# High and low sample rows as one stationary tile in the token-major products of a hybrid decoder layer

## The chip, the cores and the metric

One core of one Trainium2 chip runs one inference step of one decoder layer. The metric is the device time of one execution in microseconds (us). Engines are named as the profile names them: PE (TensorE), DVE (VectorE), ACT (ScalarE), POOL (GpSimd), SP (SyncE).

## What is computed

All arithmetic is float32. There are 512 prompt tokens and 32 sample tokens (8 sequences of 4), each of width 1024. The layer normalizes x, multiplies it by one wide input matrix, and feeds the slices to two heads: NSA (compressed, selected and windowed attention) and HGRN2 (a gated recurrence). An output product, cross attention and a SwiGLU feed-forward follow.

```python
IN = split_proj(rmsnorm(x, norm_mix), w_in)   # q, gates, k/v of cmp, sel, win, hq, hf, hi, hg
x = x + concat([rmsnorm(o_nsa), o_hg]) @ w_out
x = x + cross_attn(rmsnorm(x), mk, mv, ca_wq, ca_wo)
x = x + swiglu(rmsnorm(x), ffn_w_gate, ffn_w_up, ffn_w_down)
```

Seven 256-column chunks of w_in are computed token-major here (tokens on the output's partitions): cmp, sel, win, q0, q1 for NSA and hi0, hi1, the values of HGRN2. The outputs are, besides y, the new keys, values and states.

## The kernel before

**Split products.** Every large product is made in three passes of a rounded float32 type: weights high by rows high, weights high by rows low, weights low by rows high (`passes`, line 687). ACT writes the high half of each weight half-chunk (`split_to`, L1673, the copy at L1680). DVE or POOL writes the low half by a subtraction (`SplitsLo`, L626). Both halves have two slots, used in turn, and a slot comes free when PE is done with the half before the last. DVE makes the low halves up to q1, POOL most of the later ones. The rows are the raw input high and low (RXH, RXL) for cmp and the normalized rows (OPH, OPL) for the others, each 128 partitions by 8 contraction tiles by 544 tokens, the 32 samples last.

**Token-major chunk** (`token_major`, L689). A chunk has two halves of 4 contraction tiles. In each half PE does 4 prompt tiles x 4 x 3 matmuls with a 128-wide stationary tile of rows and 256 moving weight columns (L707). Then it does the sample block: 4 x 3 matmuls with a 32-wide stationary tile (L717) into a ring slot of its own. The ring has three PSUM slots, used in the order written out in `plan`; an item waits until the item three before it was evacuated. ACT evacuates the prompt and the sample results (L1724 to L1758). DVE then rotates the keys and, after q1, the queries (L2269, L2279); PE transposes them (L842, L859). POOL's queue meanwhile holds memsets, the page gathers (L2952) behind the end of cmp's samples, and the stores of keys and values.

**Values of HGRN2** (`values_product`, L1216). hi0 and hi1 are made the same way, in 20 steps per half-pair spread between the level scores. Their sample block (L1240) goes to a held PSUM accumulator whose two 256-column parts (for hi0 and hi1) share a bank, so PE waits for `values_in` 1 (L1237) before it starts the second. The level scores are eight rounds: PE multiplies keys by queries (L1213) into a ring item A, and DVE then widens both in place for the next level (L2621, L2622), takes the scores under a mask (L2644) and forms the next totals (L2615). PE waits for the widening before the next level. The order on PE is: hi1 13 steps, level 4, hi1 13 steps, level 5, hi1 to its end, level 6, product hg m=0, level 7, product hg m=1, and so on (L1248 to L1290). The 17th step of hi1 is the first one of a sample block, so it stands behind level 4.

**Who reads the values.** ACT copies the held sample values of both chunks to `hi` (L1968) and signals `values_in` each time. POOL waits for `values_in` 2 (L3055), builds two diagonal tiles from them (`values_diag`, L3032) and then makes the low halves of hg(0,1), hg(1,0), hg(1,1) and wout (L3058). It made that of hg(0,0) before, and the window stores in between.

```python
lo.upto(splits[("hg", 0, 0)])          # POOL, L3026
...
pool.wait_ge(sem("values_in"), 2)      # L3055
values_diag(0)
values_diag(1)
lo.upto(splits[("wout", 0, 1)])
```

Of the kernel before, what the change touches and what calls it, by code (L numbers as in the profile page):

```python
# [9 lines left out]
ALU = mybir.AluOpType  # L10
# [6 lines left out]
KT = DM // P  # L17
# [313 lines left out]
def build(nc, a, out, cat):  # L331
    ring, hold, chunk_last, chunks, splits, split_free, raws, units = plan()
    ctx = ExitStack()
    with ctx:
# [70 lines left out]


        gateT = XKA[:, 0:TOK]
        kcT = take("nsa", 9 * NCB).rearrange("p (b n) -> p b n", b=9)
        vc = take("nsa", 9 * GW).rearrange("p (b n) -> p b n", b=9)
        w2 = take("nsa", 2 * HD).rearrange("p (k n) -> p k n", k=2)  # L410
# [39 lines left out]
        Sst = take("hg", HH * QT * HK).rearrange("p (h c n) -> p h c n", h=HH, c=QT)  # L450
        S0 = take("hg", HH * 1024).rearrange("p (h n) -> p h n", h=HH)
        SQN = take("hg", 2 * 1024)
        Vbd = SQN.rearrange("p (s n) -> p s n", s=2)
        osmp, orow = hsc[0:NSMP, 0:NSAW], SQN[0:NSMP, 3 * SEQ:4 * SEQ]

# [21 lines left out]
        def rounded(name, at, n):  # L477
# [12 lines left out]
        CRH, CRL = [rounded(n, base["arena"] + 4 * at, KT * TOK).rearrange("p (k t) -> p k t", k=KT)  # L490
                    for n, at in (("crossed_hi_rows", 4096), ("crossed_lo_rows", ARENA - KT * TOK - 4))]
        MNH, MNL = [rounded(n, base["arena"] + 4 * at, 2048).rearrange("p (k n) -> p k n", k=KT)
                    for n, at in (("mem_hi", hi_at), ("mem_lo", lo_at))]
# [89 lines left out]
        def values_smp(n):  # L583

            return HOLD[0:NSMP, 512 + n * 256:768 + n * 256]

# [71 lines left out]
        def _(pe):  # L658
# [28 lines left out]
            passes = ((0, 0), (0, 1), (1, 0))  # L687

            def token_major(name, keys):  # L689

                ps = [None, None]
                rows = (RXH, RXL) if name == "cmp" else (OPH, OPL)
                for m in range(2):
                    x = splits[(name, m)]
                    pe.wait_ge(sem("weights_lo"), x + 1)
                    if name in ("cmp", "sel"):
                        pe.wait_ge(sem("raw_lo" if name == "cmp" else "normed"), (m + 1) * KH)  # L700
                    w = [half_of(T, x, KH, 256) for T in (WH, WL)]
                    if m == 0:
                        ps[0] = open_item(keys[0])
                    for tt in range(QT):
                        for k in range(KH):
                            for i, (pw, px) in enumerate(passes):
                                last = mm(ps[0][:, tt * 256:(tt + 1) * 256],  # L707
                                          rows[px][:, m * KH + k, tt * P:(tt + 1) * P], w[pw][:, k, :],
                                          start=(m == 0 and k == 0 and i == 0 and tt % 2 == 0),
                                          stop=(m == 1 and k == KH - 1 and i == 2), skip_group_check=True)  # L710
                    if m == 1:
                        last.then_inc(psum_full, 1)
                    else:
                        ps[1] = open_item(keys[1])
                    for k in range(KH):
                        for i, (pw, px) in enumerate(passes):
                            last = mm(ps[1][0:NSMP, 0:256], rows[px][:, m * KH + k, SEQ:TOK], w[pw][:, k, :],  # L717
                                      start=(m == 0 and k == 0 and i == 0),
                                      stop=(m == 1 and k == KH - 1 and i == 2))
                    last.then_inc(psum_full if m else sem("half_used"), 1)  # L720
# [45 lines left out]
            ps = open_item(("rs",))  # L766
            pe.wait_ge(sem("ones"), 1)
            for tt in range(QT + 1):
# [447 lines left out]
            def values_product(n):  # L1216
# [3 lines left out]
                for m in range(2):  # L1220
# [15 lines left out]
                    if n == 1 and m == 0:  # L1236
                        pe.wait_ge(sem("values_in"), 1)  # L1237
                    for k in range(KH):
                        for i, (pw, px) in enumerate(passes):
                            last = mm(values_smp(n), (OPH, OPL)[px][:, m * KH + k, SEQ:TOK], w[pw][:, k, :],  # L1240
                                      start=(m == 0 and k == 0 and i == 0),
                                      stop=(m == 1 and k == KH - 1 and i == 2), skip_group_check=True)
# [404 lines left out]
        def _(act):  # L1647
# [42 lines left out]
            nc.scalar.preload_act_table_set("natural_log_exp_and_others")  # L1690
            act.wait_ge(sem("sums_cleared"), 1)
            for tt in range(QT + 1):
# [29 lines left out]
            act.wait_ge(sem("x_rstd"), 1)  # L1722
            act.wait_ge(sem("cleared"), 3)
            for name, dst in (("cmp", None), ("sel", 0), ("win", 1)):  # L1724
                kp, ks_ = (name, "p"), (name, "s")
                x = splits[(name, 0)]
                split_to(x + 2)
                full(act, kp)
                if dst is None:
                    for tt in range(QT):  # L1730
                        ins = fn(ckcv[:, tt, :], p4(slot(kp))[:, tt, :], COPY, scale=rs5[:, tt:tt + 1])
                        if tt == QT - 1:
                            ins.then_inc(freed(kp), 1)
                        else:
                            step(ins)
                    split_to(x + 3)
                    full(act, ks_)
                    fn(ckcv[0:NSMP, QT, :], slot(ks_)[0:NSMP, 0:256], COPY, scale=rs5[0:NSMP, QT:QT + 1]).then_inc(
                        freed(ks_), 1)
                else:  # L1740
                    step(fn(ksw[:, 0:QT, dst, :], p4(slot(kp))[:, :, 0:GW], COPY))
                    fn(vtok[:, 0:QT, dst, :], p4(slot(kp))[:, :, GW:256], COPY).then_inc(freed(kp), 1)
                    split_to(x + 3)
                    full(act, ks_)
                    step(fn(ksw[0:NSMP, QT, dst, :], slot(ks_)[0:NSMP, 0:GW], COPY))
                    fn(vtok[0:NSMP, QT, dst, :], slot(ks_)[0:NSMP, GW:256], COPY).then_inc(freed(ks_), 1)
            copy_out(("gate", "p"), two(gateT[0:24, :]), halves(slot(("gate", "p")))[0:24])
            split_to(splits[("q0", 1)])
            for n in range(2):
# [6 lines left out]
                if n == 0:  # L1756
                    split_to(splits[("q1", 1)])
                copy_out(ks_, q4[0:NSMP, QT, :, n, :], slot(ks_)[0:NSMP, 0:256].rearrange("p (r d) -> p r d", r=NR))  # L1758
                if n == 0:
# [199 lines left out]
            for n in range(2):  # L1959
# [190 lines left out]
        def _(dve):  # L2150
# [119 lines left out]
            lo.upto(splits[("q0", 1)])  # L2270
            lo.upto(splits[("q1", 0)])
            evac(dve, ("gateT",))
# [86 lines left out]
            pe_column(1)  # L2359
            dve.wait_ge(sem("cleared"), 3)  # L2360
            for rot in range(2):
# [285 lines left out]
            def take_sample_scores():  # L2647
# [5 lines left out]
                for L in (1, 2):  # L2653
# [10 lines left out]
                    else:  # L2664
                        step(ins)

            def out_gate(h):

# [4 lines left out]
            for L in range(1, 8):  # L2673
# [263 lines left out]
        def _(pool):  # L2937
            g = nc.gpsimd
            g.memset(ss, 0.0).then_inc(sem("sums_cleared"), 1)
            g.memset(ones[:, :], 1.0).then_inc(sem("ones"), 1)  # L2940
            gather_list = [k for k in raws if gathered_tile(k)]
# [342 lines left out]
```

## Time and profile before

| | |
|---|---|
| median of 3 runs | 1206.81 us (1206.16 to 1208.61) |
| the profiled execution | span 1208.4 us from first to last instruction; the page gives no other time for it |
| instructions | 20692 |
| PE busy | 1152.2 us, 95% |
| DVE, ACT, POOL busy | 563.7, 451.5, 351.3 us |
| mean granted TensorE clock | 0.983 |
| chain that ended last | PE 85%, DVE 7%, ACT 3% |

The page tells which engine is full. A PE matmul's duration is its latency in a pipeline, so the cost of one among many is the distance between two starts. The clock column is the granted TensorE clock as a share of 2.4 GHz; the other level is 1.2 GHz, shown as 0.50.

### The profile page before, as it was taken

To read this page: it belongs to the slowest core of one execution; us is meant where nothing else is said; L and a number is where in the kernel's file an instruction comes from. 1 tells how busy PE (TensorE), PEld (TensorE's weight loads), DVE (VectorE), ACT (ScalarE), POOL (GpSimd) and SP (SyncE) were. 2 spreads that over 40 slices of the span, in tenths; PEclk is the share of its full clock that TensorE was granted. 3 is DMA by queue.
4 is the path that set the end of the run, shared out by engine and by line. 5 is a ranking of instruction groups with operands and counts; after the bars stand their busy time and mean duration, and the time that the engine had idled before them with its cause. 6 is when DMAs were issued, how large, how long until landed. Compare 5 with 4: busy or idle time off the path is not lost.

```text
span 1208.4 us, 20692 instructions
## 1 busy us (share of the span) xinstructions
PE 1152.2 (95%) x8995; PEld 1028.9 (85%) x8995; DVE 563.7 (47%) x773; ACT 451.5 (37%) x755; POOL 351.3 (29%) x222
## 2 busy tenths in 40 slices
PE   5998899989899999999999998999999999999997
PEld 3997454456789999889889886999999999999997
DVE  4412145688245664566640343764444444422332
ACT  6424355577443115221442333233333333321111
POOL 0232110210233253234023200444444444434441
PEclk9999899999999999889999999999999999999999
DMA  5342340420615151213573236223232322222221
GB/s 181 127 142 80 96 122 1 139 72 1 220 62 177 52 175 53 79 53 123 208 252 133 105 140 244 71 78 98 78 98 80 96 83 92 88 79 97 82 76 74
DMA packets 91393, 130.13 MB, mean 108 GB/s; under 512 B 6676, under 2 KB 78728, under 8 KB 89000
## 3 DMA queue, kind: packets, MB, share of 16 engines
q1 hardware_dynamic: 83448, 101.71, 25.9%
q0 software_dynamic: 7856, 27.11, 6.7%
q8 instruction: 71, 1.16, 0.4%
q14 instruction: 18, 0.15, 0.0%
HBM read 120.38 MB, written 12.59 MB: 110 GB/s over the span
## 4 chain that ended last, share of the span: by engine, by line
PE 85%; DVE 7%; ACT 3%; issue 2%; DMA 1%; SPq 0%; DVEq 0%; ACTq 0%
PE ring L733 46%; PE hold L819 6%; PE ring L707 5%; PE ring L1213 2%; PE ring L1128 2%; PE ring L1227 2%; PE ring L1412 1%; PE ring L794 1%; PE ring L914 1%; PE ring L1361 1%; PE ring L1475 1%; PE ring L717 1%; DVE weight_lo L626 1%; PE ring L925 1%; PE hold L945 1%
## 5 line engine op out<-in xcount | busy, mean ns | idle before, releaser
L626 POOL TENSOR_TENSOR weight_lo<-w_ring,weight_hi 128x1024 fp32r<-128x1024 f32 (+1 forms) x108 | 264.1, 2446 | 557.8 <-ACT weight_hi L1680 557.7
L1680 ACT ACTIVATE weight_hi<-w_ring 128x1024 fp32r<-128x1024 f32 (+1 forms) x135 | 140.3, 1040 | 387.7 <-PE ring L733 325.6
L733 PE MATMUL ring<-operand_hi,weight_hi 128*128 128x272 f32 (+1 forms) x1056 | 219.3, 289 | 0.5 <-ACT arena L1984 0.3
L733 PE MATMUL ring<-operand_lo,weight_hi 128*128 128x272 f32 (+1 forms) x1056 | 218.8, 288 | 0.0
L733 PE MATMUL ring<-operand_hi,weight_lo 128*128 128x272 f32 (+1 forms) x1056 | 217.7, 287 | 0.0
L733 PEld LDWEIGHTS ring<-operand_hi,weight_hi 128*128 128x128 f32 (+1 forms) x1056 | 164.6, 187 | 4.1 <-issue 2.8
L733 PEld LDWEIGHTS ring<-operand_lo,weight_hi 128*128 128x128 f32 (+1 forms) x1056 | 164.6, 187 | 0.4
L733 PEld LDWEIGHTS ring<-operand_hi,weight_lo 128*128 128x128 f32 (+1 forms) x1056 | 164.6, 186 | 0.4
L1660 ACT ACTIVATE arena<-ring 128x1024 f32<-128x1024 f32 (+9 forms) x85 | 61.3, 728 | 99.9 <-PE ring L733 56.8
L819 PE MATMUL hold<-arena,w_ring 128*128 128x504 f32 (+1 forms) x192 | 78.8, 531 | 4.2 <-DVE arena L2290 3.0
L2783 DVE TENSOR_TENSOR x_res<-x_res,ring 128x544 f32<-128x544 f32 x24 | 17.3, 720 | 119.8 <-PE ring L733 119.5
L733 PE MATMUL ring<-hidden_hi,weight_lo 128*128 128x272 f32 x352 | 72.9, 288 | 0.0
L733 PE MATMUL ring<-hidden_hi,weight_hi 128*128 128x272 f32 x352 | 72.8, 288 | 0.0
L733 PE MATMUL ring<-hidden_lo,weight_hi 128*128 128x272 f32 x352 | 72.6, 288 | 0.0
L2919 DVE TENSOR_TENSOR hidden_lo<-arena,hidden_hi 128x544 fp32r<-128x544 f32 x22 | 55.2, 2511 | 20.8 <-ACT hidden_hi L2138 20.8
L626 DVE TENSOR_TENSOR weight_lo<-w_ring,weight_hi 128x1024 fp32r<-128x1024 f32 (+1 forms) x27 | 32.2, 1193 | 52.1 <-ACT weight_hi L1680 51.4
L733 PEld LDWEIGHTS ring<-hidden_hi,weight_hi 128*128 128x128 f32 x352 | 55.3, 188 | 0.0
L733 PEld LDWEIGHTS ring<-hidden_lo,weight_hi 128*128 128x128 f32 x352 | 55.3, 189 | 0.0
L733 PEld LDWEIGHTS ring<-hidden_hi,weight_lo 128*128 128x128 f32 x352 | 54.9, 189 | 0.0
L2907 DVE TENSOR_TENSOR arena<-arena 128x544 f32<-128x544 f32 x22 | 24.3, 1104 | 50.8 <-ACT arena L1655 50.8
L1780 ACT ACTIVATE arena<-ring 64x512 f32<-64x512 f32 (+1 forms) x64 | 36.4, 569 | 29.7 <-PE ring L794 27.7
L1842 ACT ACTIVATE arena<-ring,small 128x128 f32<-128x128 f32 (+3 forms) x64 | 33.8, 528 | 29.5 <-PE ring L925 17.3
(441 smaller groups left out, 2201.6 us busy)
## 6 DMA issues: line engine op xcount, KB each, us to landing
w_ring<-in_w_in SPq DMA_DIRECT2D x13, 1024.0 KB, 5.4
w_ring<-in_ffn_w_gate SPq DMA_DIRECT2D x11, 1024.0 KB, 5.3
w_ring<-in_ffn_w_up SPq DMA_DIRECT2D x11, 1024.0 KB, 5.3
w_ring<-in_ffn_w_down SPq DMA_DIRECT2D x8, 1024.0 KB, 5.1
arena<-in_cache_mem_k SPq DMA_DIRECT2D x6, 1024.0 KB, 7.3
arena<-in_cache_mem_v SPq DMA_DIRECT2D x5, 1024.0 KB, 12.1
w_ring<-in_ca_wk SPq DMA_DIRECT2D x4, 1024.0 KB, 5.2
w_ring<-in_ca_wv SPq DMA_DIRECT2D x4, 1024.0 KB, 5.1
```

What stands on the lines that cost most here:

```text
L626: self.ops.tensor_tensor(half_of(WL, self.x, kk, cols), w, half_of(WH, self.x, kk, cols).bitcast(F32), ALU.subtract).then_inc(sem("weights ...
L707: last = mm(ps[0][:, tt * 256:(tt + 1) * 256], rows[px][:, m * KH + k, tt * P:(tt + 1) * P], w[pw][:, k, :], start=(m == 0 and k == 0 and ...
L733: last = mm(ps[0:cols, hf * 512:hf * 512 + HALF], half_of((WH, WL)[pw], x, KT, cols)[:, i, :], (xh, xl)[px][:, k, hf * HALF:(hf + 1) * HAL ...
L819: last = mm(o, w[:, k, :], v[:, m, :, e, half:half + nb], start=(k == 0), stop=(k == 15))
L1128: last = mm(ps[:, hf * 512:hf * 512 + HALF], half_of((WH, WL)[pw], x)[:, k, :], (OPH, OPL)[px][:, k, hf * HALF:(hf + 1) * HALF], start=(k ...
L1213: last = mm(ps[:, at:at + nq], hK[:, h, cs], past(hQ[:, h, cs], L), start=True, stop=True)
L1660: fn(out_, in_, COPY).then_inc(freed(key), 1)
L1680: fn(half_of(WH, y, kk, cols), w, COPY).then_inc(sem("weights_hi"), 1)
L1780: ins = fn(dst[e * HD:(e + 1) * HD, :, g, :], from_[g * HD:(g + 1) * HD, :, e, :], COPY)
L1842: ins = fn(Pb[:, n % 2, g * 512:g * 512 + L], ps[:, g * 512:g * 512 + L], EXP, bias=snm[:, x:x + 1], accum_out=DEN[:, i, at:at + 1])
L2907: step(tt_(t, t, fsig[:, m, :], ALU.mult))
L2919: tt_(HIDL[:, j, :], htmp, HIDH[:, j, :].bitcast(F32), ALU.subtract).then_inc(sem("hidden"), 1)
```

## The change

For each of the three row sources (raw, normalized for NSA, the same again for hi) POOL copies the 32 sample columns of the high and of the low rows next to each other into a pair tile, 64 columns per contraction tile. A sample block then has two matmuls per contraction tile instead of three: weights high with the 64-wide pair, which gives high products on output partitions 0 to 31 and low products on 32 to 63, and weights low with the 32 high columns, added on partitions 0 to 31. Partitions 32 to 63 must be added afterwards: ACT copies them to SBUF (`sample_low`), and DVE adds them to partitions 0 to 31 on the way out of PSUM. PE waits for `sample_pairs` before a sample block. For hi, DVE's additions come after levels 4 and 7, and they signal `values_in` in ACT's place. The names `cleared` and `ones` of start-up signals are merged, and the waits count accordingly.

```diff
@@ PE
+            def sample_product(o, pairs, row, w, k):
+                mm(o[0:2 * NSMP], pairs[:, row].rearrange("p x t -> p (x t)"), w[0][:, k, :], start=(row == 0),
+                   stop=(row == KT - 1), skip_group_check=True)
+                return mm(o[0:NSMP], pairs[:, row, 0, :], w[1][:, k, :], start=False, stop=(row == KT - 1),
+                          skip_group_check=True)
...
+                    pe.wait_ge(sem("sample_pairs"), 2 if name == "cmp" else 4)
                     for k in range(KH):
-                        for i, (pw, px) in enumerate(passes):
-                            last = mm(ps[1][0:NSMP, 0:256], rows[px][:, m * KH + k, SEQ:TOK], w[pw][:, k, :],
...
+                        last = sample_product(ps[1][:, 0:256], pairs, m * KH + k, w, k)
...
                     if n == 1 and m == 0:
                         pe.wait_ge(sem("values_in"), 1)
+                    pe.wait_ge(sem("sample_pairs"), 6)
                     for k in range(KH):
...
+                        last = sample_product(values_smp(n), hg_pairs, m * KH + k, w, k)
@@ ACT
+            def sample_low(key, n, **scaled):
+                full(act, key)
+                if n >= 2:
+                    evac(act, (("cmp", "sel", "win")[n - 2], "s"))
+                fn(SLO[:, n % 2, :], slot(key)[NSMP:2 * NSMP, 0:256], COPY, **scaled).then_inc(sem("sample_low"), 1)
...
-                fn(hi[0:NSMP, QT, cs], values_smp(n), COPY).then_inc(sem("values_in"), 1)
+                fn(VLO[:, n, :], values_smp(n)[NSMP:2 * NSMP], COPY).then_inc(sem("sample_low"), 1)
@@ DVE
-            lo.upto(splits[("q0", 0)])
+            dve.wait_ge(sem("cleared"), 5)
+            def sample_sum(key, n, out_, at=0, cols=256, last=True):
+                dve.wait_ge(sem("sample_low"), n + 1)
...
+            lo.upto(splits[("sel", 1)])
+            key = ("cmp", "s")
+            dve.wait_ge(sem("sample_low"), 1)
+            stt(ckcv[0:NSMP, QT, :], slot(key)[0:NSMP, 0:256], rs5[0:NSMP, QT:QT + 1], SLO[:, 0, :], ALU.mult,
+                ALU.add).then_inc(freed(key), 1)
+            evac(dve, key)
+            for n, name in ((1, "sel"), (2, "win")):
+                lo.upto(splits[("win", 1)] if n == 1 else splits[("q0", 0)])
+                for part, rows_ in enumerate((ksw, vtok)):
+                    sample_sum((name, "s"), n, rows_[0:NSMP, QT, n - 1, :].rearrange("p (g d) -> p g d", d=HD),
+                               part * GW, GW, part == 1)
...
             lo.upto(splits[("q1", 0)])
+            sample_sum(("q0", "s"), 3, qs4[:, :, 0, :])
...
             lo.upto(DVE_SPLITS)
+            sample_sum(("q1", "s"), 4, qs4[:, :, 1, :])
...
+            def sample_values_sum(n):
+                dve.wait_ge(sem("sample_low"), 5 + n + 1)
+                tt_(hi[0:NSMP, QT, n * 256:(n + 1) * 256], values_smp(n)[0:NSMP], VLO[:, n, :], ALU.add).then_inc(
+                    sem("values_in"), 1)
...
                 if L == 2:
                     take_sample_scores()
+                if L in (4, 7):
+                    sample_values_sum(L // 7)
             dve.sem_inc(sem("scores_done"), 1)
@@ POOL
+            def sample_columns(dst, *both):
+                for x in range(2):
+                    g.tensor_copy(dst[:, :, x, :], both[x][:, :, SEQ:TOK]).then_inc(sem("sample_pairs"), 1)
+            pool.wait_ge(sem("raw_hi"), KT)
+            pool.wait_ge(sem("raw_lo"), KT)
+            sample_columns(raw_pairs, RXH, RXL)
+            pool.wait_ge(sem("normed_hi"), KT)
+            pool.wait_ge(sem("normed"), KT)
+            sample_columns(norm_pairs, OPH, OPL)
             pool.wait_ge(sem("pages_in"), 16 * NPAGE)
...
+            lo.upto(splits[("hq", 0, 0)])
+            pool.wait_ge(sem("nsa_sum"), 1)
+            sample_columns(hg_pairs, OPH, OPL)
             lo.upto(splits[("hg", 0, 0)])
```

## Rows read from the trace of the kernel before

**Rows 1.** The page, busy time, share of the span and instructions of each engine.

```profile
PE 1152.2 (95%) x8995; PEld 1028.9 (85%) x8995; DVE 563.7 (47%) x773; ACT 451.5 (37%) x755; POOL 351.3 (29%) x222
```

**Rows 2.** Windows: length, each engine's busy us (instructions), granted clock, DMA share, GB/s.

```profile
27.90:104.00 76.10, 76.10 (x656) 74.12 (x655) 25.71 (x36) 23.10 (x37) 24.04 (x39) 1.00 0.41 121
```

**Rows 3.** PE's waits after 454 us: total us, times, longest us.

```profile
PE ring L1412 <- DVE weight_lo L626: 5.2, 9, 0.8
```

**Rows 4.** One line, L717: duration ns min/median/max, first and last start.

```profile
L717 PE MATMUL ring<-weight_hi,operand_hi x32: 276/276/276, 48.4 to 103.7; 128*32 128x256 f32 x32
```

**Rows 5.** Timeline of PE around cmp's first sample block: start us, us, instruction.

```profile
34.55 0.28 PE L717 MATMUL ring<-weight_hi,raw_hi 128*32 128x256 f32 x1
...
35.91 0.28 PE L707 MATMUL ring<-weight_hi,raw_hi 128*128 128x256 f32 x1
```

**Rows 6.** Timelines of POOL, DVE and ACT around the places of the copies.

```profile
13.55 0.55 POOL L2958 MEMSET arena<- 128x512 f32 x1
...
44.08 1.18 POOL L2952 DMA_INDIRECT arena<-in_cache_cmp_k,page_rows  x1 [16.93 <-PE ring L717]
...
26.63 0.79 DVE L2240 SCALAR_TENSOR_TENSOR raw_lo<-ring,vectors,raw_hi 128x544 fp32r<-128x544 f32 x1
...
42.01 1.54 DVE L2260 TENSOR_TENSOR operand_lo<-arena,operand_hi 128x544 fp32r<-128x544 f32 x2
...
360.03 0.69 DVE L2566 TENSOR_TENSOR arena<-arena 128x512 f32<-128x512 f32 x1
...
363.33 1.05 ACT L1680 ACTIVATE weight_hi<-w_ring 128x1024 fp32r<-128x1024 f32 x1
```

**Rows 7.** Timelines of PE and ACT at the end of q1.

```profile
104.00 1.53 PE L842 MATMUL ring<-cst,arena 128*128 128x128 f32 x10
...
104.20 0.38 ACT L1660 ACTIVATE arena<-ring 32x256 f32<-32x256 f32 x1 [0.32 <-PE ring L717]
```

**Rows 8.** Timelines of DVE, PE and POOL around level 4.

```profile
424.83 0.29 DVE L2615 TENSOR_TENSOR arena<-arena 128x128 f32<-128x128 f32 x1
428.08 1.23 DVE L2621 TENSOR_TENSOR arena<-arena 128x1024 f32<-128x1024 f32 x1 [2.95 <-PE ring L1213]
...
430.35 1.31 DVE L2644 COPY_PREDICATED arena<-cst,ring 128x1024 f32<-128x1024 int32 x1
431.70 2.47 DVE L2615 TENSOR_TENSOR arena<-arena 128x64 f32<-128x64 f32 x1
...
428.91 0.28 PE L1240 MATMUL hold<-weight_hi,operand_hi 128*32 128x256 f32 x1
...
431.67 2.42 POOL L626 TENSOR_TENSOR weight_lo<-w_ring,weight_hi 128x1024 fp32r<-128x1024 f32 x1 [11.68 <-ACT weight_hi L1680]
```

**Rows 9.** Timelines of ACT, POOL, PE and DVE from hi1's end to level 7.

```profile
441.89 0.36 ACT L1968 ACTIVATE arena<-hold 32x256 f32<-32x256 f32 x1
...
442.33 3.75 POOL L3032 TENSOR_TENSOR arena<-arena,cst 32x1024 f32<-32x1024 f32 x2 [0.55 <-ACT arena L1968]
446.05 3.41 POOL L626 TENSOR_TENSOR weight_lo<-w_ring,weight_hi 128x1024 fp32r<-128x1024 f32 x1
...
450.60 3.79 PE L1213 MATMUL ring<-arena 128*128 128x64 f32 x32
454.19 0.50 PE L733 MATMUL ring<-operand_hi,weight_hi 128*128 128x272 f32 x2
...
454.48 1.87 DVE L2621 TENSOR_TENSOR arena<-arena 128x1024 f32<-128x1024 f32 x1 [2.52 <-PE ring L1213]
```

**Rows 10.** A window at half clock, and PE's timeline within another such spell.

```profile
483.70:493.90 10.20, 10.20 (x44) 8.70 (x43) 5.19 (x6) 0.87 (x2) 3.67 (x2) 0.50 0.60 187
...
520.56 0.82 PE L1361 MATMUL ring<-operand_hi,weight_hi 128*128 128x272 f32 x2
...
524.36 0.56 PE L1361 MATMUL ring<-operand_hi,weight_lo 128*128 128x272 f32 x2
```

More of the change, by code:

```diff
@@ L404, in build @@
         HX, HT = HXA[:, 0:1008].rearrange("p (s n) -> p s n", s=2), HXA[:, 1008:1512]
+        SLO = HXA[0:NSMP, TOK:TOK + 512].rearrange("p (s n) -> p s n", s=2)
         gateT = XKA[:, 0:TOK]
         kcT = take("nsa", 9 * NCB).rearrange("p (b n) -> p b n", b=9)
+        pairs_at = (top["nsa"] + 7) // 8 * 8
         vc = take("nsa", 9 * GW).rearrange("p (b n) -> p b n", b=9)
@@ L451, in build @@
         S0 = take("hg", HH * 1024).rearrange("p (h n) -> p h n", h=HH)
+        hg_pairs_at = (top["hg"] + 519) // 8 * 8
         SQN = take("hg", 2 * 1024)
         Vbd = SQN.rearrange("p (s n) -> p s n", s=2)
+        VLO = SQN[0:NSMP, 0:512].rearrange("p (s n) -> p s n", s=2)
         osmp, orow = hsc[0:NSMP, 0:NSAW], SQN[0:NSMP, 3 * SEQ:4 * SEQ]
@@ L491, in build @@
                     for n, at in (("crossed_hi_rows", 4096), ("crossed_lo_rows", ARENA - KT * TOK - 4))]
+        raw_pairs, norm_pairs, hg_pairs = [rounded(n, base["arena"] + 4 * at, 2 * NSMP * KT).rearrange(
+            "p (k x t) -> p k x t", k=KT, x=2) for n, at in (
+                ("raw_pairs", pairs_at), ("norm_pairs", pairs_at + 512), ("hg_pairs", hg_pairs_at))]
         MNH, MNL = [rounded(n, base["arena"] + 4 * at, 2048).rearrange("p (k n) -> p k n", k=KT)
@@ L583, in values_smp @@
         def values_smp(n):
-            return HOLD[0:NSMP, 512 + n * 256:768 + n * 256]
+            return HOLD[0:2 * NSMP, 512 + n * 256:768 + n * 256]
         def values_smp_full(e, n):
@@ L687, in _ @@
             passes = ((0, 0), (0, 1), (1, 0))
+            def sample_product(o, pairs, row, w, k):
[3 more added lines that the diff above has]
+                          skip_group_check=True)
             def token_major(name, keys):
                 ps = [None, None]
-                rows = (RXH, RXL) if name == "cmp" else (OPH, OPL)
+                rows, pairs = ((RXH, RXL), raw_pairs) if name == "cmp" else ((OPH, OPL), norm_pairs)
                 for m in range(2):
@@ L766, in _ @@
             ps = open_item(("rs",))
-            pe.wait_ge(sem("ones"), 1)
+            pe.wait_ge(sem("cleared"), 2)
             for tt in range(QT + 1):
@@ L1237, in values_product @@
                         pe.wait_ge(sem("values_in"), 1)
+                    pe.wait_ge(sem("sample_pairs"), 6)
                     for k in range(KH):
[L1239 to L1242, printed above, removed]
+                        last = sample_product(values_smp(n), hg_pairs, m * KH + k, w, k)
                         if k == KH - 1:
@@ L1690, in _ @@
             nc.scalar.preload_act_table_set("natural_log_exp_and_others")
-            act.wait_ge(sem("sums_cleared"), 1)
+            act.wait_ge(sem("cleared"), 1)
             for tt in range(QT + 1):
@@ L1736, in _ @@
                     split_to(x + 3)
-                    full(act, ks_)
-                    fn(ckcv[0:NSMP, QT, :], slot(ks_)[0:NSMP, 0:256], COPY, scale=rs5[0:NSMP, QT:QT + 1]).then_inc(
-                        freed(ks_), 1)
+                    sample_low(ks_, 0, scale=rs5[0:NSMP, QT:QT + 1])
                 else:
@@ L1743, in _ @@
                     split_to(x + 3)
-                    full(act, ks_)
-                    step(fn(ksw[0:NSMP, QT, dst, :], slot(ks_)[0:NSMP, 0:GW], COPY))
-                    fn(vtok[0:NSMP, QT, dst, :], slot(ks_)[0:NSMP, GW:256], COPY).then_inc(freed(ks_), 1)
+                    sample_low(ks_, 1 + dst)
             copy_out(("gate", "p"), two(gateT[0:24, :]), halves(slot(("gate", "p")))[0:24])
@@ L2264, in _ @@
             dve.wait_ge(sem("cst_in"), 16)
-            lo.upto(splits[("q0", 0)])
+            dve.wait_ge(sem("cleared"), 5)
+            def sample_sum(key, n, out_, at=0, cols=256, last=True):
+                dve.wait_ge(sem("sample_low"), n + 1)
+                ins = tt_(out_, slot(key)[0:NSMP, at:at + cols].rearrange("p (r d) -> p r d", d=HD),
+                          SLO[:, n % 2, at:at + cols].rearrange("p (r d) -> p r d", d=HD), ALU.add)
+                if last:
+                    ins.then_inc(freed(key), 1)
+                    evac(dve, key)
+                else:
+                    step(ins)
+            lo.upto(splits[("sel", 1)])
[3 more added lines that the diff above has]
+                ALU.add).then_inc(freed(key), 1)
+            evac(dve, key)
+            for n, name in ((1, "sel"), (2, "win")):
[3 more added lines that the diff above has]
+                               part * GW, GW, part == 1)
             for s in ("sel", "win"):
@@ L2359, in _ @@
             pe_column(1)
-            dve.wait_ge(sem("cleared"), 3)
+            dve.wait_ge(sem("cleared"), 5)
             for rot in range(2):
@@ L2938, in _ @@
             g = nc.gpsimd
-            g.memset(ss, 0.0).then_inc(sem("sums_cleared"), 1)
-            g.memset(ones[:, :], 1.0).then_inc(sem("ones"), 1)
+            g.memset(ss, 0.0).then_inc(sem("cleared"), 1)
+            g.memset(ones[:, :], 1.0).then_inc(sem("cleared"), 1)
             gather_list = [k for k in raws if gathered_tile(k)]
```

7 lines of the change are left out of this document (3 added, 4 removed).

## The prediction

> **What bounds the kernel now.** The page comes first: TensorE (PE) is busy 95% of the span [rows 1]. The view by windows says where it has room: from 27.9 to 104 us, the token-major products of the NSA projections, PE has no idle time, at the full clock [rows 2]. The view of PE's waits shows no large one later: the largest sum behind the changed stretches is 5.2 us in nine pieces, the longest 0.8 us [rows 3]. So nearly everything hangs on PE's instruction stream: work taken out of it is won, and a new wait inside it is paid in full, because no slack behind it could take it up. Then I read the engines' order in time around the places where the change adds waits.
>
> **Removed.** Each sample block (one contraction half of one chunk) has 12 matmuls on a 32-wide stationary tile. The view of one line shows 276 ns each [rows 4], but that is pipelined latency; what counts is the distance between starts. Twelve take from 34.55 to 35.91 us, 0.113 us each [rows 5]. Over 7 chunks (cmp, sel, win, q0, q1, hi0, hi1) times 8 contraction tiles, one of three goes: 56 x 0.113 = **6.3 us**, 4.5 of it before 104 us and 1.8 in hi0 and hi1. The new tile is 64 wide. The last of those twelve steps is the change back to a 128-wide tile and costs no more than the others [rows 5], so I take 0.113 for both new matmuls. Bounds: if each of the 112 stood alone for its 276 ns, the change would lose 112 x 0.163 = 18 us; nothing in rows 5 points there.
>
> **Six copies on GpSimd (POOL).** They gather high and low columns, 256 elements each. Nearest rows: a memset of 512 columns, 0.55 us, and the subtraction of 1024 columns, 2.42 us [rows 6, 8]; I take 0.5, near the memset, because the size is nearer. The raw pair waits for the last low row (the eighth is written by 27.4 us) and is due at 34.55. The norm pair waits for the last operand_lo, at 43.55 [rows 6], and ends at 44.6; PE wants it in the first half of sel, about 48 x 0.113 = 5.4 us after 42.1, so at 47.5: covered. At 2.42 us a copy PE would wait 0.9 us. The four gathers queued behind start at about 44.7 instead of 44.08 [rows 6]; PE uses their rows only behind the key transposes of rows 7, 60 us on. The third pair stands in POOL's queue before the low half of hq(0,1). The sum for which the copies wait ends at 360.72; the high half that this low half needs is written from 363.33 to 364.38 [rows 6]. Two copies fit between: nothing on the path.
>
> **Evacuations.** ACT now copies only the low partials and DVE adds. In cmp, sel and win the ring slots are wanted several microseconds later: nothing. In q1 the chain is ACT's 0.38 us copy, then an add of about 0.36, after the last sample matmul, 0.85 us with signals; meanwhile PE does the ten key transposes, 104.00 to 105.53 [rows 7]. Hidden, by 0.6 us; without that cover it would cost 0.85.
>
> **First added wait: values_in for hi1.** PE may not start the first sample block of hi1 before the samples of hi0 are out of the same accumulator. So far ACT did that, ready long before. Now DVE adds them after its work on level 4. In the trace DVE starts level 4 at 428.08, when PE has finished those scores, and PE starts the sample block at 428.91 [rows 8]. DVE's level 4 ends at 431.66 and the total of the next level follows at 431.70. That total took 2.47 us where the same one for another level took 0.29 [rows 8]; a POOL subtraction ran beside it, released by the very sample block that now waits. I therefore take 0.29, then an add like ACT's 0.36 [rows 9]: done near 432.4. Stall **3.5 us** (5.7 if the total stays at 2.47). The Trainium skill (GPSIMD Engine Reference, section 1, Specifications) says that GpSimd and VectorE share SBUF interfaces, with contention for two-input operations; by it alone the long total belongs to the overlap and leaves with it. The rows agree, and without the skill they give the same choice.
>
> **Second added wait, the larger: values_in for POOL.** POOL's order is: low half of hg(0,0), window stores, wait for both value sums, values_diag(0) and (1), low half of hg(0,1). Before, ACT delivered the second by 442.25; POOL built the diagonals from 442.33 in 3.75 us and the low half came at 446.05 to 449.46, ahead of PE's need [rows 9]. Now the second sum is behind level 7 in DVE's order. PE issues level 7 at 450.60, **after** hg m=0, and the very next work is hg m=1, which needs the low half of hg(0,1). In the clock of the old trace: DVE starts level 7 at 454.48, takes 3.6 us like level 4 (no next total), plus the sum, 0.4: 458.5. POOL then does the diagonals, 3.75, and the subtraction, 2.42: 464.8 with signals. PE wanted it at 454.19 [rows 9]. Stall **10.6 us**; bounds 10.3, and 12.5 if diagonals and subtraction meet DVE's gate products. Behind the waiting POOL stand the low halves of hg(1,0) and hg(1,1) too: their high halves are ready by then, and each takes 2.4 us against some 48 x 0.12 = 5.8 us of PE work per product (0.113 scaled to 272 columns), so no third stall. POOL no longer disturbs DVE in level 6, which gives back the 0.1 us PE waited before level 7.
>
> **The clock.** The trace has a half-clock spell of 10.2 us at 483.7 [rows 10]. In dense product work at 1.2 GHz, in a later spell, 16 matmuls of 272 columns take 3.80 us (520.56 to 524.36), 0.238 each, against 0.113 for 256 columns at 2.4 GHz [rows 5]. So half rate costs half of its time. PE had been sparse before that. A stall of 10.6 us is the longest the kernel would have, and I expect PE to come back at 1.2 GHz and need about 4 us of dense work, as there. Price **2 us**, between 0 (no fall) and 5.1 (a whole spell of 10.2 us). The Trainium skill (TensorE: Matmul & The Clock Gate, Part 1) says that idleness lowers the clock to half and sustained work restores it; without the rule the sum would stop at 1214.5, with it it is the forecast. The rows show the fall, but none shows it after pure idleness.
>
> **Sum.** -6.3 + 3.5 + 10.6 - 0.1 + 2 = +9.7 us. The profiled span is 1208.4 us, so its successor should be 1218.1. The page marks no run as the profiled one; the median, 1206.81, is 1.6 below that span. Against the median: 1206.8 + 9.7 = **1216.5 us**.
>
> **Rivals.**
> (a) Both stalls, clock never falls: 1214.5. For it: no row shows a fall after pure idleness.
> (b) Clock falls in the first stall too, or a longer spell: another 2 to 3, 1218.5 to 1219.6.
> (c) The early 4.5 us is swallowed between 104 and 390 us, because the gathers, the one early work that is later than before, become late for their transposes: 1221.0. Against it: over 60 us lie between.
> (d) Not slower: PE does not stand for hg(0,1). Place: POOL's wait for the second value sum. The diagonals and the subtraction need 6.2 us, so the sum must be ready before 454.2 - 6.2 = 448.0, less what other work PE finds; beyond that point each microsecond is paid. It would take the sum to go ahead of level 7 in DVE's stream. Then only the first stall counts: -6.3 + 3.5 = -2.8, 1204.0. With the first stall short by chance as well, 1200.5. Against it: the order of both queues in the code.
> (e) The two matmuls of a pair do not overlap and the pair saves nothing: +6.3 on the forecast, 1222.8; against it rows 5.
>
> **Numbers.** A measurement of this kernel can tell 0.2%, 2.4 us, from no change. Forecast (both stalls, one fall) 0.58; (a) 0.14; (b) 0.13; (c) 0.05; (e) 0.04; (d) 0.03 faster; another 0.03 for a mixture within 0.2%. Hence faster 0.03, same 0.03, slower 0.94. The range takes in (a), (b) and the bounds of both stalls, with 2 us below (a) for slack I failed to see: 1212.0 to 1221.0.
>
> **What would show it.** Two new rows in PE's waits: about 3.5 us before a sample block of hi1, released by DVE's add, and over 10 us before the product hg m=1, released by POOL's subtraction. POOL should wait for DVE before the diagonals at about 457, and the granted clock be 0.5 for some microseconds behind the long stall. At 104 us PE should be 4.5 us ahead. Wrong if PE's wait before hg m=1 is under 5 us, if the token-major stretch is not shorter by 4 us, or if PE waits for sample_pairs anywhere.

## The result and the profile after

The kernel after the change takes 1223.28 us (median of 6 runs, 1221.07 to 1224.86); the kernel before, run beside it, 1207.71 us (6 runs, 1201.79 to 1212.21). The ratio is 1.0121, 95% interval 1.0093 to 1.0150. So it is slower, by 11 to 18 us; the forecast was +9.7 us and 1216.5, with 1221.0 as the upper end. The three runs that the forecast started from have a median of 1206.8, which is low: over the 71 runs of the kernel before that this study has beside its experiments the median is 1209.6 (1200.4 to 1216.2).

The page's first part, against [rows 1]:

```profile
span 1221.8 us, 20612 instructions
...
PE 1151.8 (94%) x8939; PEld 1028.9 (84%) x8939; DVE 558.3 (46%) x782; ACT 451.3 (37%) x753; POOL 353.3 (29%) x228
...
PEclk9998989999999988779999999999999999999999
```

PE has its 56 matmuls less, but its busy time fell by only 0.4 us (a matmul at the lower clock is busy longer), and the span grew by 13.4 us. PE's waits, over the whole run (total us, times, longest). L745 is the product of hg, L698 the pair's matmul in a sample block, L1225 the level scores:

```profile
PE ring L745 <- POOL weight_lo L633: 10.8, 1, 10.8
...
PE hold L698 <- DVE arena L2710: 3.3, 1, 3.3
...
PE ring L1225 <- ACT arena L1979: 0.6, 2, 0.3
```

None of these three is in the trace of before. The first two are the stalls that were forecast (10.6 and 3.5). The third is small and was not: with shorter sample blocks PE comes to levels 3 and 6 before ACT has freed the ring slot of the hi prompt products (0.3 us each).

The first stall, timelines of DVE, PE and ACT around level 4 (answers to [rows 8]):

```profile
423.57 1.22 DVE L2684 COPY_PREDICATED arena<-cst,ring 128x1024 f32<-128x1024 int32 x1
424.82 0.23 DVE L2655 TENSOR_TENSOR arena<-arena 128x64 f32<-128x64 f32 x1
425.08 0.41 DVE L2710 TENSOR_TENSOR arena<-hold,arena 32x256 f32<-32x256 f32 x1
...
425.55 0.33 PE L698 MATMUL hold<-weight_hi,hg_pairs 128*64 128x256 f32 x1 [3.26 <-DVE arena L2710]
...
427.20 1.06 ACT L1690 ACTIVATE weight_hi<-w_ring 128x1024 fp32r<-128x1024 f32 x1 [16.53 <-PE hold L700]
```

The total that took 2.47 us takes 0.23 now: the POOL subtraction that ran beside it comes later, as forecast. The rule of the Trainium skill that the prediction cites (GPSIMD Engine Reference, section 1, Specifications) is borne out by it.

The second stall, timelines of PE, DVE and POOL (answers to [rows 9]):

```profile
451.98 1.23 DVE L2661 TENSOR_TENSOR arena<-arena 128x1024 f32<-128x1024 f32 x1 [5.78 <-PE ring L1225]
...
455.57 0.41 DVE L2710 TENSOR_TENSOR arena<-hold,arena 32x256 f32<-32x256 f32 x1
...
456.07 4.16 POOL L3095 TENSOR_TENSOR arena<-arena,cst 32x1024 f32<-32x1024 f32 x2 [17.63 <-DVE arena L2710]
460.20 4.68 POOL L633 TENSOR_TENSOR weight_lo<-w_ring,weight_hi 128x1024 fp32r<-128x1024 f32 x2
...
462.68 0.79 PE L745 MATMUL ring<-operand_hi,weight_hi 128*128 128x272 f32 x2 [10.79 <-POOL weight_lo L633]
```

From DVE's start of level 7 to PE's start of hg m=1 it is 10.7 us. Each link is the forecast one; the diagonals took 4.16 us instead of 3.75, beside DVE's gate product.

Windows of the kernel after (length, busy us and instructions of PE, PEld, DVE, ACT, POOL, then granted clock, DMA share, GB/s): behind level 4, the second stall, the product after it, and two stretches further on.

```profile
425.50:430.20 4.70, 4.65 (x27) 4.54 (x27) 0.00 (x0) 1.06 (x1) 1.86 (x1) 0.64 0.00 0
...
451.90:462.70 10.80, 0.02 (x1) 0.05 (x1) 4.61 (x5) 0.02 (x1) 6.63 (x4) 0.57 0.00 0
462.70:470.80 8.10, 8.10 (x49) 8.10 (x50) 0.00 (x0) 0.00 (x0) 2.19 (x1) 0.73 0.51 132
...
494.30:504.60 10.30, 10.30 (x44) 8.80 (x44) 5.00 (x5) 0.69 (x2) 3.47 (x2) 0.50 0.62 184
524.90:538.60 13.70, 12.89 (x45) 10.58 (x44) 4.80 (x7) 1.97 (x3) 0.00 (x0) 0.51 0.01 1
```

The clock fell while PE did nothing at all (mean 0.57 in the second stall), which no row of before could show, and stayed at 1.2 GHz for the first part of the product hg m=1. It also fell just behind the **first** stall (0.64), where the forecast had no term.

### The profile page after: what moved, and what is told of

Same layout as the page of the kernel before. It is cut to its first block, busy times and chain, and to the rows that moved or that the text cites. A ratio compares the mean times of both kernels' runs of the same rounds, so it can differ in the third digit from the quotient of the medians.

```text
span 1221.8 us, 20612 instructions
## 1 busy us (share of the span) xinstructions
PE 1151.8 (94%) x8939; PEld 1028.9 (84%) x8939; DVE 558.3 (46%) x782; ACT 451.3 (37%) x753; POOL 353.3 (29%) x228
## 4 chain that ended last, share of the span: by engine, by line
PE 83%; DVE 8%; ACT 4%; issue 2%; DMA 2%; another core or an unknown queue 1%; POOL 1%; SPq 0%; DVEq 0%; ACTq 0%
PE ring L745 47%; PE hold L831 6%; PE ring L721 5%; PE ring L1225 2%; PE ring L1239 2%; PE ring L1140 2%; PE ring L1422 1%; PE ring L926 1%; PE ring L1371 1%; PE ring L806 1%; PE ring L1485 1%; DMA arena<-in_cache_mem_v 1%; DVE weight_lo L633 1%; PE ring L937 1%
## 5 line engine op out<-in xcount | busy, mean ns | idle before, releaser
L745 PE MATMUL ring<-operand_hi,weight_hi 128*128 128x272 f32 (+1 forms) x1056 | 220.2, 290 | 11.5 <-POOL weight_lo L633 10.8
L745 PE MATMUL ring<-operand_lo,weight_hi 128*128 128x272 f32 (+1 forms) x1056 | 219.6, 289 | 0.0
L745 PE MATMUL ring<-operand_hi,weight_lo 128*128 128x272 f32 (+1 forms) x1056 | 218.5, 288 | 0.0
L745 PEld LDWEIGHTS ring<-operand_hi,weight_hi 128*128 128x128 f32 (+1 forms) x1056 | 165.5, 188 | 15.3 <-issue 13.7
L745 PEld LDWEIGHTS ring<-operand_hi,weight_lo 128*128 128x128 f32 (+1 forms) x1056 | 165.4, 187 | 0.4
L745 PEld LDWEIGHTS ring<-operand_lo,weight_hi 128*128 128x128 f32 (+1 forms) x1056 | 165.3, 187 | 0.4
L1670 ACT ACTIVATE arena<-ring 128x1024 f32<-128x1024 f32 (+8 forms) x83 | 60.5, 736 | 99.8 <-PE ring L745 57.0
L745 PE MATMUL ring<-hidden_hi,weight_lo 128*128 128x272 f32 x352 | 72.9, 288 | 0.0
L745 PE MATMUL ring<-hidden_hi,weight_hi 128*128 128x272 f32 x352 | 72.8, 288 | 0.0
L745 PE MATMUL ring<-hidden_lo,weight_hi 128*128 128x272 f32 x352 | 72.6, 288 | 0.0
L745 PEld LDWEIGHTS ring<-hidden_hi,weight_hi 128*128 128x128 f32 x352 | 55.4, 188 | 0.0
L745 PEld LDWEIGHTS ring<-hidden_lo,weight_hi 128*128 128x128 f32 x352 | 55.3, 189 | 0.0
L745 PEld LDWEIGHTS ring<-hidden_hi,weight_lo 128*128 128x128 f32 x352 | 54.9, 189 | 0.0
L1856 ACT ACTIVATE arena<-ring,small 128x128 f32<-128x128 f32 (+3 forms) x64 | 33.7, 527 | 29.6 <-PE ring L937 17.3
```

The source lines that it names most:

```text
L745: last = mm(ps[0:cols, hf * 512:hf * 512 + HALF], half_of((WH, WL)[pw], x, KT, cols)[:, i, :], (xh, xl)[px][:, k, hf * HALF:(hf + 1) * HAL ...
L1670: fn(out_, in_, COPY).then_inc(freed(key), 1)
L1856: ins = fn(Pb[:, n % 2, g * 512:g * 512 + L], ps[:, g * 512:g * 512 + L], EXP, bias=snm[:, x:x + 1], accum_out=DEN[:, i, at:at + 1])
```

## How the runs are read

The runs of one kernel lie 4 to 16 us apart, more than most effects here. Each run lists its mean granted clock. Half-clock time, taken as 2 x (1 - mean clock) x span, was 38.5 us on average in the 71 runs of before, and their span grows by 0.42 us for each microsecond of it (correlation 0.96). So beside the ratio I give **span x mean clock** (the difference of medians in the last column), which takes work at half clock out: for one kernel it spreads by only 0.9 to 2.1 us (standard deviation), against 1.2 to 5.5 for the time. It has one flaw: PE's idle time at half clock counts half.

| kernel | runs | median us | ratio to before, 95% | span x clock, less before |
|---|---|---|---|---|
| before (beside the experiments) | 71 | 1209.6 | | 0 (1187.6 to 1188.2) |
| after, first time | 6 | 1223.3 | 1.0121 (1.0093 to 1.0150) | +3.9 |
| after_again | 6 | 1224.8 | 1.0144 (1.0101 to 1.0188) | +3.8 |
| a_first_wait_off | 12 | 1212.1 | 1.0019 (0.9993 to 1.0045) | +1.6 |
| b_second_wait_off | 13 | 1208.5 | 0.9988 (0.9965 to 1.0011) | -2.3 |
| c_both_waits_off | 9 | 1202.8 | 0.9925 (0.9896 to 0.9955) | -5.2 |
| d_sums_earlier | 12 | 1206.0 | 0.9945 (0.9919 to 0.9971) | -6.4 |
| d_again | 12 | 1205.7 | 0.9965 (0.9938 to 0.9993) | -5.1 |
| e_waits_alone | 6 | 1225.5 | 1.0156 (1.0104 to 1.0208) | +7.9 |
| f_early_pairs | 12 | 1203.0 | 0.9970 (0.9939 to 1.0002) | -5.1 |
| h_stall_filled | 6 | 1219.0 | 1.0103 (1.0061 to 1.0145) | +8.2 |
| h_again | 9 | 1218.2 | 1.0073 (1.0048 to 1.0098) | +8.9 |
| i_both_stalls_filled | 8 | 1220.5 | 1.0079 (1.0044 to 1.0113) | +9.1 |

## The experiments

The theories, as the expectations name them. S: the two stalls, with the clock each costs, make the loss, and the pairs gain 6.3 us. R: the pairs, copies and additions themselves cost the 3.7 us by which the spans differ more than forecast. C: those 3.7 us are half-clock spells further on that fall as they fall. D: the stalls bring these later spells with them.

The first four were run side by side: the two stalls, each taken away alone, both, and both in another way.

**a_first_wait_off.** DVE adds the sample values of hi0 one level earlier.

```diff
-                if L in (4, 7):
+                if L in (3, 7):
                     sample_values_sum(L // 7)
```

> The kernel after the change, but DVE adds the sample values of hi0 behind level 3 instead of level 4, so that PE's wait before the first sample block of hi1 goes. Theory S (the two added stalls, each with the clock it costs, make the loss; the products gain 6.3 us): this takes away 3.4 us of stall and the 1.8 us of half clock behind it, so it stands 6 to 8 us above the kernel before and 5 us under the kernel after; the wait before the product hg m=1 stays at 10.8 us with half clock behind it. Rival R (the 3.7 us by which the loss exceeded the forecast come from the pair products, copies and additions themselves): 10 to 12 us above the kernel before. Rival C (the 3.7 us are half-clock spells further on, which fall as they fall): like S, but with half-clock time between 480 and 540 us that differs from the 20.4 us of the kernel before by chance.

The first wait is gone, the second is 10.8 us as before. The time is only 1.5 us above the kernel before by medians, not 6 to 8: under every theory's number. By span x clock it is +1.6 where -6.3 + 10.8 + 0.6 (the small waits for ACT) less 4 (half of some 8 us idle at half clock in its trace) makes +1.1. So the work is as in theory S; what is missing is half-clock time elsewhere. Its 12 runs had 41.2 us of it on average, hardly more than the 38.5 of before, although its trace has the spell of 13.7 us that starts in the second stall. That taking away a 3.3 us stall brought 11 us is not explained by S.

**b_second_wait_off.** POOL makes two low halves before it waits for the values.

```diff
+            lo.upto(splits[("hg", 1, 0)])
             pool.wait_ge(sem("values_in"), 2)
             values_diag(0)
```

> The kernel after the change, but POOL makes the low halves of hg(0,1) and hg(1,0) before it waits for the two value sums. Theory S: PE's wait before the product hg m=1 goes (10.8 us to under 0.5) and the 2.0 us of half clock behind it, so the kernel stands at -6.3 + 3.4 + 1.8 = about 1 us under the kernel before, within 3 us of it; the first wait of 3.3 us stays, with the half clock at 426 us. If not the queue order on POOL but something else held PE there, the wait stays above 5 us. Rival R: 2 to 4 us above the kernel before.

PE's only large wait from 370 to 560 us:

```profile
PE hold L698 <- DVE arena L2710: 3.3, 1, 3.3
```

PE no longer waits before hg m=1, so it was POOL's queue order that held it. Span x clock says -2.3, where -6.3 + 3.3 + 0.6 makes -2.4; the time is 2.2 us under before, as expected within the stated 3 us. R wanted 2 to 4 us above before, and the interval ends at 1.0011, 1.3 us above: R is refuted here.

**c_both_waits_off** has both edits.

> Both edits of the two kernels above. Theory S: no added wait is left, PE issues 56 matmuls less, and the kernel stands about 6.3 us (0.5%) under the kernel before, 5 to 8. Rival R: only 1 to 4 us under it. If the two stalls were not additive (the second one taking up what the first one cost), this would stand nearer to the one with only the second wait off than 4 us.

7.9 us under before by medians (0.7%), -5.2 by span x clock, and 5.7 us under b. Neither R nor a large overlap of the two stalls fits.

**d_sums_earlier.** Both additions earlier, POOL's order as the change left it.

```diff
-                if L in (4, 7):
-                    sample_values_sum(L // 7)
+                if L in (3, 5):
+                    sample_values_sum(L // 5)
```

> The kernel after the change, but DVE adds the sample values behind levels 3 and 5, with POOL's order as the change left it. Theory S: the second sum ends when ACT's copy ended before the change, so POOL's wait costs nothing, and the kernel stands 6.3 us under the kernel before, the same as with both waits off within 1.5 us. DVE may wait up to 3 us for ACT's low copy behind level 5, out of PE's way. If it were the diagonals on POOL as such and not the late sum, a wait of over 2 us before the product hg m=1 would stay.

The other edit brings the same gain by span x clock: -6.4, against -5.2 for c. By medians it is 4.7 us under before, less than the 6.3 expected, and 3.2 above c, where 1.5 was allowed; its runs had 42.3 us at half clock, those of c 35.0. POOL's timeline, in the trace of d_again:

```profile
436.25 3.75 POOL L3095 TENSOR_TENSOR arena<-arena,cst 32x1024 f32<-32x1024 f32 x2 [0.72 <-DVE arena L2710]
439.97 3.39 POOL L633 TENSOR_TENSOR weight_lo<-w_ring,weight_hi 128x1024 fp32r<-128x1024 f32 x1
```

The diagonals and the low half of hg(0,1) have the durations of [rows 9] and end at 443.4, in PE's time for hg m=0. The diagonals never were the trouble, only the late sum.

The next four were again run side by side.

**after_again** is the kernel after, unchanged.

> The kernel after the change as it is, on the same chip as the next three, for the size of the effect and how it spreads. Both theories: 11 to 15 us above the kernel before. Theory C (what the loss has above the forecast is half-clock time that falls as it falls): the two waits are 3.3 and 10.8 us again, the product of span and mean granted clock, which takes most half-clock time out, stands 3 to 5 us above the kernel before in every run, and the half-clock spells after 480 us sum to another length than the 27.3 us of the first trace of this kernel. Theory D (the stall brings the later spells with it): the spells after 480 us sum to 27 us again, against 20.4 before.

19.2 us above the before beside it by medians (11 to 15 were expected; 15.2 above the median of all 71), waits of 10.8 and 3.3, span x clock +3.8. The half-clock spells behind 480 us sum to 20.4 us in this trace, not 27.3 as in the first. So their length changes with no edit, and one trace can't price them. But the mean over all 12 runs is 59.5 us of half clock, 21 more than before: that part is no chance.

**e_waits_alone.** The kernel before, with ACT's signal passed on by DVE where the change has its additions, and nothing else (the start-up signals share one semaphore).

```diff
-                fn(hi[0:NSMP, QT, cs], values_smp(n), COPY).then_inc(sem("values_in"), 1)
+                fn(hi[0:NSMP, QT, cs], values_smp(n), COPY).then_inc(sem("sample_low"), 1)
...
+                if L in (4, 7):
+                    dve.wait_ge(sem("sample_low"), L // 7 + 1)
+                    dve.sem_inc(sem("values_in"), 1)
```

> The kernel before with only the waits of the change: three matmuls per tile, ACT copies the hi samples as before, but the signal values_in goes through DVE behind levels 4 and 7; no pairs, no copies, no additions. Theory S: stalls of 3.0 and 10.4 us (0.4 us less each, the addition is missing) and the half clock behind them, 2 to 4 us: 15 to 18 us above the kernel before, some 3 above the kernel after plus what pairs save. Rival R (the pairs save less than 6.3 us): under 14 us above the kernel before, about where the kernel after is.

```profile
PE ring L733 <- POOL weight_lo L626: 10.0, 1, 10.0
PE hold L1240 <- DVEq L2685: 2.9, 1, 2.9
```

The waits alone give stalls of 2.9 and 10.0 us and make the kernel slower by 1.0 to 2.1%, with no pair in it. The median is 19.9 us above the before beside it, over the 15 to 18 expected, and span x clock +7.9 (2.9 + 10.0 less half of the 8 to 9 us idle at half clock makes about 8.6). The change's loss is its waits. Span x clock is 4.1 higher than that of after_again, which is what the pairs save there net of 1.2 us longer stalls and 0.6 us of small waits (6.3 - 1.8 = 4.5).

**f_early_pairs.** Pairs in cmp, sel, win, q0 and q1, the hi part as before.

> The pairs of cmp, sel, win, q0 and q1 alone; hi0 and hi1 as before, and no added wait there. Theory S: 40 matmuls less, 4.5 us under the kernel before (3.5 to 5.5), in span times clock too. If POOL's copies, DVE's additions or later gathers cost anything on the path, it is less: 0 to 3 us under.

-5.1 in span x clock; by medians it is 2.6 us under before, and the ratio's interval, 0.9939 to 1.0002, just reaches no change. So only span x clock shows it: the 40 matmuls (4.5 us) are won whole, and copies, additions and later gathers cost nothing on the path.

**h_stall_filled** gives PE work to do in the second stall, to see what the idleness costs beyond its own length.

```diff
             for m in range(HH):
+                if m == 1:
+                    pe.wait_ge(hold_free, hold[("As",)] + 1)
+                    for x in range(88):
+                        mm(HOLD[0:NSMP, 0:256], OPH[:, x % KT, 0:NSMP], OPH[:, x % KT, 0:256], start=True, stop=True)
```

> The kernel after the change with 88 matmuls of 256 columns (on 32 columns of operand_hi, into a free part of the held accumulator, read by nobody) between level 7 and the product hg m=1, which PE does while it would wait: about 88 x 0.113 = 10 us. Theory S with the clock as told: PE is kept busy, the granted clock stays at 1.0 through the stall, the product hg m=1 takes 6 us instead of 8.2, and the kernel stands 2 us under the kernel after, 9 to 12 above the kernel before. If the half clock there does not come from PE's idleness, the product takes 8 us again and the time is that of the kernel after.

Windows of the filled stall and of the product hg m=1 behind it:

```profile
454.30:464.70 10.40, 10.40 (x90) 9.40 (x89) 4.63 (x5) 0.22 (x1) 6.01 (x3) 1.00 0.00 0
465.30:471.50 6.20, 6.13 (x49) 6.16 (x50) 0.00 (x0) 0.00 (x0) 2.31 (x1) 1.00 0.61 169
```

The clock stays at 2.4 GHz and the product takes 6.2 us, not 8.1. A wait of 0.6 us for POOL's subtraction is left, so the same chain through DVE and POOL still sets when the product starts. The kernel with 88 useless matmuls more is **5.8 us faster** than the kernel after run beside it (medians 1219.0 and 1224.8; the means differ by 5.1), not the 2 expected; its half-clock time is 41.8 us, that of after_again 59.9. Over the 15 runs of h and h_again and the 12 of after the means differ by 5.2 us.

**i_both_stalls_filled** fills the first stall too, with 28 matmuls before PE's wait for the hi0 values.

> The kernel after the change with 88 filling matmuls in the second stall (as in h_stall_filled) and 28 more in the first, between level 4 and the first sample block of hi1 (28 x 0.113 = 3.2 us, same operands, read by nobody). Theory S: the half clock of 3.4 us behind the first stall, at 426 to 430 us, is gone, and the stretch from there to level 5 is 1.7 us shorter; 1 to 2 us under the kernel with the second stall filled. If the fall behind the first stall comes from something other than PE's idleness, the spell stays and the two kernels are equal.

Windows behind level 4: first of this kernel, then (second fence) of h_stall_filled, where the first stall is left idle.

```profile
421.20:425.60 4.40, 4.39 (x38) 3.83 (x36) 3.31 (x5) 0.00 (x0) 0.00 (x0) 1.00 0.00 0
425.60:427.70 2.10, 2.10 (x21) 2.10 (x20) 0.00 (x0) 1.06 (x1) 0.68 (x1) 1.00 0.00 0
```

```profile
423.80:428.00 4.20, 1.09 (x9) 0.89 (x8) 4.04 (x5) 0.00 (x0) 0.00 (x0) 1.00 0.00 0
428.00:432.80 4.80, 4.65 (x27) 4.58 (x28) 0.10 (x1) 1.06 (x1) 1.97 (x1) 0.64 0.00 0
```

The half clock behind the first stall is gone, so here a stall of 3.3 us, between products that keep PE full, was enough to lose the clock. The other traces agree: a spell of 3.4 us stands there in all six whose first stall is idle (both of after, b, e, both of h) and in none of the other seven. The whole kernel doesn't show the 1.7 us gained, though: its median is 2.2 us above h_again run beside it (means 1.2 us, 8 and 9 runs, which lie 11 and 7 us apart; too few to tell), and half-clock time averages 42.0 us in its runs against 38.4. The trace has a spell at 490 to 500 us, while the second trace of h has none there.

**h_again** and **d_again** are the same kernels once more.

> The kernel with the second stall filled once more, beside the one above and for a second look at its half-clock spells. Expected: 9 to 13 us above the kernel before, span times clock 8 above. Theory C: the spells behind 500 us, which summed to 17 us in its first trace, sum to something else; theory D: 17 again.

> The kernel with DVE's additions behind levels 3 and 5 once more, as the version that beats both: 5 to 7 us (0.4 to 0.6%) under the kernel before, span times clock 6.3 under, no added wait of PE above 0.4 us.

h is 8.4 us above before by medians, a little under the 9 to 13 expected, and 8.9 in span x clock; the spells behind 500 us sum to 17 again, with another of 3.4 at 754. d is faster than before both times, by 0.35% and 0.55%, but the second time by 4.1 us (-5.1 in span x clock) where 5 to 7 was expected. No wait of PE at hi1 or hg is left in d_again; one of the nine short waits of [rows 3] is 1.8 us long instead of 0.8, and it is so in c too.

## Why the prediction was wrong, step by step

The direction and both mechanisms were right; the time lies 2.3 us over the range. In its own terms (span against span) the forecast was +9.7 and the two traces differ by +13.4.

- **Removed, 6.3 us: right.** From the first cmp product to the key transposes it is 76.05 us before (27.95 to 104.00) and 71.99 after (27.19 to 99.18). Of the forecast 4.5 us that is 4.1: the first cmp matmuls start 0.21 us apart, until 29.6 us before and until 30.1 after, and five more of them do so after (about 0.5 us). By span x clock f and d show the whole gain when nothing is added. A 64-wide tile costs no more than a 32-wide one: starts of the two in turn stand 0.11 us apart.
- **Copies and evacuations, nothing: right.** POOL's timeline has the first four:

```profile
26.85 1.43 POOL L3012 CAST raw_pairs<-raw_hi 128x256 fp32r<-128x256 f32 x1 [13.27 <-DVEq L2257]
28.22 0.89 POOL L3012 CAST raw_pairs<-raw_lo 128x256 fp32r<-128x256 f32 x1
42.98 0.40 POOL L3012 CAST norm_pairs<-operand_hi 128x256 fp32r<-128x256 f32 x1 [13.86 <-DVE operand_lo L2274]
43.32 0.40 POOL L3012 CAST norm_pairs<-operand_lo 128x256 fp32r<-128x256 f32 x1
```

  The raw pair took longer, with DVE at work, and was still ready some 5 us early; PE never waited for a pair. The addition of q1 ended at 100.35, under the ten transposes, which end at 100.71.
- **First wait, 3.5 us: right** (3.3), by the choice of the short total. **Second wait, 10.6 us: right** (10.8); b shows that it is POOL's order. These two decided the direction, and it was no luck.
- **The 0.6 us of small waits for ACT was missed**: the forecast counted the shorter sample block as won and did not ask what PE would meet earlier.
- **"The clock. Price 2 us" is the step that failed.** The forecast let the clock fall once and priced the product behind it: for that product 2 us is right, 8.1 us against 6.2. But it left the first stall out, where 4.7 us of work ran at 0.64, 1.7 us; i shows that this fall is caused by the idleness. And the stalls came with more half-clock time than stands behind them. The 12 runs of after average 59.5 us of it, those of before 38.5. Of the 21 more, 8 to 9 are in the idle stall and free; the other 12 cost half, 6 us. 4 us of that are the two places named. Filling the second stall alone brought the time down by 5.8 us (5.2 over all runs of both kernels). So the term measures about 6 us, not 2, and the sum is -6.3 + 3.3 + 10.8 + 0.6 + 6 = +14.4, where the medians of the two sets of runs give +15.6 and +19.2 and the means of 12 and 71 runs +14.5. In the two traces alone, whose spans differ by 13.4, the clock has 13.4 less the 8.4 of the other terms, 5.0.
- **What stood before the half-clock spells was read loosely.** The prediction says that PE had been sparse. That fits the later spell of [rows 10], at 520, at best: PE had waited 0.8 us shortly before it. It doesn't fit the one at 483.7. In the 10.7 us before that, in the trace of before, PE was busy all the time and at full clock; sixteen of its last matmuls had only four columns. Window and timeline:

```profile
473.00:483.70 10.70, 10.70 (x91) 10.64 (x90) 5.70 (x16) 6.00 (x11) 3.59 (x3) 1.00 0.01 2
...
480.94 1.85 PE L1305 MATMUL ring<-arena 128*128 128x4 f32 x16
```

  So neither spell could tell what a stall of 3.3 us costs in clock, and the first stall got no term.
- **Rival (b)**, another 2 to 3 us of clock, has the right mechanism, had 0.13 and should have been the forecast; its 1218.5 to 1219.6 is still 4 us short. (c) and (e) have times nearer to the result, 1221.0 and 1222.8, but both are refuted by f. Rival (d) named the right place: with only the first stall left it gave -2.8, and b measured -2.2; in d both sums are early enough, and the loss turns into a gain.
- The base played a part: the three runs shown were 2.8 us under the median of 71. With +9.7 on 1209.6 the forecast would be 1219.3, 4 us short instead of 7.

**Open:** where the half-clock time falls that costs the last 2 us. It is not behind 480 us as theory D has it. In the four traces with the second stall idle (both of after, a, e) the spells from 480 to 560 us sum to 27.3, 20.4, 6.8 and 27.3 us, in the nine others to between 3.4 and 27.3; the mean is 20.5 in both groups. What stands in those four and in no other is one spell of 13.7 us that starts in the stall. The later spells come in the kernel before too, the first of them with PE not idle before it, and no experiment here tells what sets them off or how long they last.

**Which version to keep.** d (additions behind levels 3 and 5) and c both beat the two kernels: 0.35 to 0.75% under before.

## What to carry to other kernels

When a signal moves to another engine's stream, take the place it gets there and ask for each waiting queue what stands behind the wait: here POOL's wait, not PE's, cost 10.8 us, because the next weights were queued behind it. In a kernel that is 95% PE, a stall costs more than its length: price each PE stall with the clock it loses; here one of 3.3 us lost it too. Where runs spread by a percent, print the mean granted clock beside each time before comparing.

## What the runs showed of the hardware

- Useless matmuls in a stall made the kernel 5.8 us faster than leaving PE idle (h against after_again; 5.2 over all runs of both kernels).
- The spread of runs of one kernel, 1200 to 1216 us for before, goes nearly all with the granted clock: 0.42 us of span per microsecond at 1.2 GHz, correlation 0.96 over 71 runs.
- The granted clock falls while PE is idle (0.57 on average over the stall of 10.8 us; behind the one of 3.3 us the work soon ran at 1.2 GHz, 0.64 on average) and comes back some 4 us into dense work. This is what the Trainium skill says (TensorE: Matmul & The Clock Gate, Part 1), and the traces agree. They also have spells at 1.2 GHz where PE was busy just before: 10.2 us at 483.7 in the kernel before.
- A GpSimd copy of 128x256 elements took 0.40 us alone and 1.43 us beside VectorE work.
